# Low parts of the key/value weights on VectorE, between pieces of the dt chain

**Trace summary.** How to read it: one execution, slowest core, us unless ns; L and a number is a source line. 1 busy time by engine, 2 the same in 40 slices (tenths; PEclk the granted TensorE clock), 3 DMA queues, 4 the chain that set the end, 5 groups by cost and what they waited for, 6 DMA issues and landing times.

```text
span 2051.1 us, 40312 instructions
## 1 busy us (share of the span) xinstructions
PE 1977.6 (96%) x13942; PEld 1894.3 (92%) x13942; DVE 1183.1 (58%) x2065; ACT 826.9 (40%) x1521; POOL 867.0 (42%) x568
## 2 busy tenths in 40 slices
PE   3999999999999999998999999999889999999998
PEld 2999999999999999988999999999789999999986
DVE  6445544544454344384888888888922557563433
ACT  6444444444433333344666666666611212000011
POOL 5788887888777777460000000000112323332800
PEclk9999999999999999999999999999999999999999
DMA  5232323323221212256756666666864895744131
GB/s 143 68 119 83 116 95 116 102 98 117 93 72 51 82 52 71 71 155 220 219 177 211 204 215 187 187 207 189 260 202 147 257 252 186 270 155 165 51 103 73
DMA packets 343732, 299.51 MB, mean 146 GB/s; under 512 B 19751, under 2 KB 306071, under 8 KB 342609
## 3 DMA queue, kind: packets, MB, share of 16 engines
q1 hardware_dynamic: 269266, 201.14, 32.7%
q10 hardware_dynamic: 74410, 97.68, 14.1%
HBM read 222.50 MB, written 76.49 MB: 146 GB/s over the span
## 4 chain that ended last, share of the span: by engine, by line
PE 89%; DVE 5%; DMA 2%; POOL 1%; issue 1%; ACT 1%; SPq 0%; ACTq 0%; DVEq 0%; POOLq 0%
PE acc L212 33%; PE pm L1841 31%; PE acc L1841 8%; PE pm L2060 5%; PE pm L1948 3%; PE pm L1963 1%; PE pm L1980 1%; PE pm L1949 1%; PE pm L1946 1%; DVE arena L1462 1%; PE pm L1912 1%; PE pm L1926 1%; PE pm L1940 1%; DVE ulo L1604 1%; POOL slo L811 0%
## 5 line engine op out<-in xcount | busy, mean ns | idle before, releaser
L212 PE MATMUL acc<-uhi,whi 128*128 128x344 f32 x1560 | 517.8, 332 | 10.7 <-DVE wlo L1487 4.9
L212 PE MATMUL acc<-ulo,whi 128*128 128x344 f32 x1560 | 500.6, 321 | 0.0
L212 PE MATMUL acc<-uhi,wlo 128*128 128x344 f32 x1560 | 500.2, 321 | 0.0
L777 POOL TENSOR_TENSOR blo<-wraw,bhi 128x512 fp32r<-128x512 f32 x240 | 344.5, 1439 | 149.0 <-ACT bhi L879 149.0
L203 POOL TENSOR_SCALAR whi<-raw 128x1024 fp32r<-128x1024 f32 x33 | 43.9, 1331 | 847.1 <-DMA raw<-in_w_a_out 584.9
L212 PEld LDWEIGHTS acc<-uhi,whi 128*128 128x128 f32 x1560 | 295.8, 190 | 23.2 <-issue 15.6
L212 PEld LDWEIGHTS acc<-uhi,wlo 128*128 128x128 f32 x1560 | 295.2, 189 | 5.0 <-issue 4.1
L212 PEld LDWEIGHTS acc<-ulo,whi 128*128 128x128 f32 x1560 | 295.3, 189 | 0.0
L1841 PE MATMUL pm<-slo,bhi 128*128 128x258 f32 x960 | 272.2, 284 | 0.0
L1841 PE MATMUL pm<-shi,bhi 128*128 128x258 f32 x960 | 271.9, 283 | 0.0
L1841 PE MATMUL pm<-shi,blo 128*128 128x258 f32 x960 | 271.7, 283 | 0.0
(11 more groups left out here) (317 smaller groups left out, 4071.1 us busy)
## 6 DMA issues: line engine op xcount, KB each, us to landing
wraw<-in_w_in SPq DMA_DIRECT2D x80, 512.0 KB, 4.7
raw<-in_w_in SPq DMA_DIRECT2D x33, 512.0 KB, 4.9
stage<-s_g SPq DMA_DIRECT2D x32, 516.0 KB, 4.4
arena<-s_cs SPq DMA_DIRECT2D x32, 512.0 KB, 5.7
s_g<-stage ACTq DMA_DIRECT2D x24, 516.0 KB, 2.8
s_xbc<-room ACTq DMA_DIRECT2D x24, 512.0 KB, 2.7
raw<-in_w_mem_kv SPq DMA_DIRECT2D x16, 512.0 KB, 3.9
arena<-s_xbc SPq DMA_DIRECT2D x32, 256.0 KB, 4.7
```

What stands on the lines that cost most here:

```text
L212: mm = pe.matmul(out, w[r][:, k, :], a[:, k, c0:c0 + n], start=k == 0 and s == 0, stop=k == KT - 1 and s == 2)
L777: pool.tensor_tensor(slot(blo, j), source_of(b, j), slot(bhi, j).bitcast(F32), ALU.subtract).then_inc(b_split, 1)
```

**Timings so far.**

| What | us |
|---|---|
| median of 3 runs | 2051.57 |
| the profiled execution, time | 2052.81 |
| the profiled execution, span | 2051.1 |
| TensorE busy in the span | 1977.6 (96%) |
| VectorE busy | 1183.1 (58%) |
| GpSimd busy | 867.0 (42%) |
| ScalarE busy | 826.9 (40%) |

**Computes.**

```python
u = rmsnorm(x, norm_w)
proj = u @ w_in                                    # z, xBC, dt, q, gates ...
kv = rmsnorm(mem, mem_norm_w) @ w_mem_kv           # 256 x 1024 times 1024 x 2048
dt = softplus(sdt + dt_bias)
a  = -exp(a_log)
cs = cumsum(dt * a)                                # in chunks of 128 tokens
y, h_new = ssd_scan(xs, dt, a, bm, cm, h0)         # the main loop
```

**Change tried.** VectorE instead of GpSimd forms the low parts of all sixteen key/value tiles; they stand at fixed places between operations of the dt chain (`low_weight`). GpSimd has nothing to do in this stretch. ScalarE's order is changed to fit: the first read-out and the next high part stand before the SiLU of the tips and the exponentials, and the exponential `dd` stands after two turns of three and not after three. SyncE issues the second, third and fourth key/value load before the small loads, and the last ones in other places among the stores of `cs` and `dd`. TensorE does the first three products before a transpose that stood behind the first.

```diff
@@ SyncE
             sp.wait_ge(multiplied, 2 * NJ * PAIRS)
+            load_w(sp, kv_tile(0, 1), kv_src(1))
+            load_w(sp, kv_tile(0, 2), kv_src(2))
             for n in range(2):
                 sp.wait_ge(c_saved[n], 16 * (XP + (KT if n else 0)))
             for i, s in enumerate(f_saved):
                 sp.wait_ge(s, 16 * FP * (2 if i == 3 else 1))
-            load_w(sp, kv_tile(0, 1), kv_src(1))
-            load_w(sp, kv_tile(0, 2), kv_src(2))
+            load_w(sp, kv_tile(1, 0), kv_src(3))
...
-            with sp.Fori(1, 5) as i:
+            for j in range(1, 3):
+                load_w(sp, kv_tile(1, j), kv_src(3 + j))
+            with sp.Fori(2, 4) as i:
                 for j in range(3):
                     load_w(sp, kv_tile(i, j), kv_src(i * 3 + j))
             sp.wait_ge(cs_ready, 1)
...
-            load_w(sp, kv_tile(5, 0), kv_src(15))
+            load_w(sp, kv_tile(4, 0), kv_src(12))
             sp.wait_ge(dd_ready, 2)
             sp.dma_start(s_dd, dd[0:HEADS, :, :]).then_inc(cs_saved, 16)
+            load_w(sp, kv_tile(4, 1), kv_src(13))
+            load_w(sp, kv_tile(4, 2), kv_src(14))
             sp.wait_ge(cs_saved, 80)
...
+            load_w(sp, kv_tile(5, 0), kv_src(15))
             load_cs(0, 0)
@@ GpSimd
-            def low_w(t):
-                pool.wait_ge(w_high[t[1]], t[0] + 1)
-                pool.tensor_tensor(wlo[t[1]][:], raw[t[1]][:], whi[t[1]][:].bitcast(F32), ALU.subtract).then_inc(w_split[t[1]], 1)
-            with pool.Fori(0, 5) as i:
-                for j in range(3):
-                    low_w(kv_tile(i, j))
-            low_w(kv_tile(5, 0))
@@ ScalarE
+            act.wait_ge(u_low, 8 * STEPS + 2 * (NM // P))
+            kv_turn(0, 0)
             act.wait_ge(tip_step, 8)
...
-            for i in range(3):
+            for j in range(1, 3):
+                kv_turn(0, j)
+            for j in range(3):
+                kv_turn(1, j)
+            act.wait_ge(dt_ready, 1)
+            act.activation(dd[0:HEADS, 0, :], da[0:HEADS, QT:], ACT.Exp).then_inc(dd_ready, 1)
+            with act.Fori(2, 4) as i:
                 for j in range(3):
                     kv_turn(i, j)
-            act.wait_ge(dt_ready, 1)
-            act.activation(dd[0:HEADS, 0, :], da[0:HEADS, QT:], ACT.Exp).then_inc(dd_ready, 1)
@@ VectorE
+            def low_weight(t):
+                dve.wait_ge(w_high[t[1]], t[0] + 1)
+                dve.tensor_tensor(wlo[t[1]][:], raw[t[1]][:], whi[t[1]][:].bitcast(F32), ALU.subtract).then_inc(w_split[t[1]], 1)
+            low_weight(kv_tile(0, 0))
             for m in range(NM // P):
...
+            for j in range(1, 3):
+                low_weight(kv_tile(0, j))
             dve.wait_ge(tip_step, 4)
...
+            low_weight(kv_tile(1, 0))
             dve.wait_ge(dt_exp, 2)
...
             step(dve.tensor_tensor(zz, zz, expo, ALU.mult))
+            low_weight(kv_tile(1, 1))
...
                 step(dve.scalar_tensor_tensor(csv, csv, 1.0 / (2 * n + 1), expo, ALU.add, ALU.mult))
+                if n == LOG1P_TERMS - 3:
+                    low_weight(kv_tile(1, 2))
+            low_weight(kv_tile(2, 0))
             step(dve.scalar_tensor_tensor(csv, csv, 1.0, zz, ALU.add, ALU.mult))
...
             dve.tensor_scalar(da, dtv, aneg, None, ALU.mult).then_inc(dt_ready, 1)
+            low_weight(kv_tile(2, 1))
...
             dve.tensor_copy(dd[H, 1, :], dtv[H, QT:]).then_inc(dd_ready, 1)
+            low_weight(kv_tile(2, 2))
...
+            low_weight(kv_tile(3, 0))
             dve.memset(hT, 0.0).then_inc(h_added, 1)
+            for j in range(1, 3):
+                low_weight(kv_tile(3, j))
+            for j in range(3):
+                low_weight(kv_tile(4, j))
+            low_weight(kv_tile(5, 0))
             dve.wait_ge(dec_in, 16 * 2)
@@ TensorE
-            kv_product(kv_tile(0, 0), 0)
+            for j in range(3):
+                kv_product(kv_tile(0, j), 0)
             pe.wait_ge(tip_step, 9)
             pe.transpose(pm[1][0:64, 0:P], bcx.rearrange("p t b -> p (t b)"), ident[:]).then_inc(par_turned, 1)
-            for j in range(1, 3):
-                kv_product(kv_tile(0, j), 0)
```

More of the change, by code:

```diff
@@ L1035, in _, with kv_turn @@
                 high_w(kv_tile(0, j))
+            def kv_turn(i, j):
+                keep_kv(kv_tile(i, j), i * 3 + j)
+                high_w(kv_tile(i + 1, j))
+            act.wait_ge(u_low, 8 * STEPS + 2 * (NM // P))
+            kv_turn(0, 0)
             act.wait_ge(tip_step, 8)
@@ L1044, in _ @@
             act.activation(aneg, alog, ACT.Exp).then_inc(dt_exp, 1)
[L1045 to L1048, removed]
-            for i in range(3):
+            for j in range(1, 3):
[5 more added lines that the diff above has]
+            with act.Fori(2, 4) as i:
                 for j in range(3):
                     kv_turn(i, j)
-            act.wait_ge(dt_ready, 1)
-            act.activation(dd[0:HEADS, 0, :], da[0:HEADS, QT:], ACT.Exp).then_inc(dd_ready, 1)
-            for j in range(3):
-                kv_turn(3, j)
             kv_turn(4, 0)
@@ L1484, in _ @@
             dve.tensor_tensor(dec_xdt, dec_x, dec_dd[:, :, 1, :], ALU.mult).then_inc(dec_ready, 1)
-            t = main_tile(0, 0)
-            dve.wait_ge(w_high[0], t[0] + 1)
-            dve.tensor_tensor(wlo[0][:], raw[0][:], whi[0][:].bitcast(F32), ALU.subtract).then_inc(w_split[0], 1)
+            low_weight(main_tile(0, 0))
             dve.wait_ge(pre_turned, 1)
@@ L1577, in inverse_root @@
                 dve.tensor_tensor(rs2, rs2, nw2, ALU.mult).then_inc(rs2_step, 1)
[L1578 to L1582, removed]
             def dve_group(c, g, last=False):
@@ L1591, in dve_group @@
                 if not last:
-                    low_main(c if g < GROUPS - 1 else c + 1, (g + 1) % GROUPS)
+                    low_weight(main_tile(c if g < GROUPS - 1 else c + 1, (g + 1) % GROUPS))
                 outputs(c, g)
```

**Predicted.** TensorE was taken to bound the kernel nearly everywhere (96% busy). About 13 us of waits and lower clock won, less 3 us of late low parts, gave about 10 us: 2042 us, between 2038 and 2048 us.

**Outcome.** Faster: a run takes 0.57% less time than it did.

The changed kernel takes 2040.86 us (median of 6 runs, 2038.56 to 2043.13) against 2051.94 us (6 runs of the kernel before, in the same rounds). The ratio is 0.9943, with a 95% interval of 0.9930 to 0.9956: about 11.7 us faster.

What follows compares the result with a forecast made beforehand.

Steps and rivals of the forecast that it cites:

- What could be won: Key/value stretch on TensorE: 9.6 us of waits plus lower clock, about 1.7 us after each long wait; about 13 us at most.
- What stands against it: Middle of the dt chain: four or five products find low parts 0.5 to 1 us late in VectorE's order, about 3 us.
- How much sooner the chain ends: VectorE's dt chain: slow steps shrink some 15 us together, seven or eight low parts in between cost about 9 us.
- That the load would wait only for its buffer: First main weight: its load no longer waits behind cs and dd; low part ready about when the last key/value product ends.
- That the terms add up: TensorE's path: 13 us won less 3 us of late low parts, about 10 us, carried to the end.
- the change removes most of the causes: Key/value stretch: the change removes most causes of the waits and lower clock, about 13 us at most.
- The other side: VectorE, blocked by ScalarE's high parts, exposes 1.22 us before 13 products, 16 us; about 2055 us; slower by over 0.2%: 0.07.

**Why the prediction was right.**

The forecast was 2042 us, between 2038 and 2048; the time is 2040.86 us, 11.7 us below before by the ratio of 0.9943. The main cause: with GpSimd idle, VectorE's dt chain is no longer held up. Eight of its steps take 3.66 us where they took 14.12, the cumulative sum ends 14.0 us earlier (903.48 and not 917.50 us), and SyncE, whose new order lets it use that, loads the first main weight at 919.98 us and not at 928.56. With the whole change in place and GpSimd given sixteen subtractions that nothing needs, the kernel takes 2059.74 us, 18.9 us more.

- **What could be won.** The forecast took 9.6 us of waits of TensorE (2.9 before a transpose, 1.8 for low parts, 4.9 before the first main weight) and 3.4 us of lower clock behind the two long ones. That was right. In the trace after, the 2.9 and the 4.9 are zero. The granted clock of before was 0.83 from 880 to 890 us, 0.87 from 930 to 940 and 0.96 from 940 to 950, which is 1.7 + 1.3 + 0.4 us; in these stretches it is now 1.00, the higher of its two levels (2.4 GHz). In both cases it had fallen behind a wait of TensorE, and with the waits the loss went too. A part of the first wait was GpSimd's doing as well: three steps for the tips on VectorE took 5.41 us beside its subtractions and take 1.32 now, and with the low parts moved alone the wait before the transpose was 1.6 us and not 2.9.
- **What stands against it.** The forecast was 3 us of low parts that come late in VectorE's order, at four or five products. It is 1.6 us at three (1.0, 0.4 and 0.2). The sum with the measured terms is 9.6 + 3.4 - 1.6 = 11.4 us; the stretch from the dt tile's first matmul to the second main weight's is 10.9 us shorter. The forecast of 10 us was a little low because of this term.
- **How much sooner the chain ends.** The forecast was about 15 us saved on slow steps and 9 us spent on low parts in between, so 6 us. Measured: the chain ends 14.0 us sooner. The steps from the reciprocal to the end of the series and the one behind it, 25.2 us before (1.80, 1.86, 2.50, 2.38, 14.12, 2.50), take 7.0 us after, of which the reciprocal has the same 1.80; and only four low parts, 4.9 us, stand between the reciprocal and the scan, where the forecast had seven or eight. This term was mis-sized, but it hardly reaches the time: the load of the first main weight goes out 0.09 us after its buffer is free, so that a chain that ended somewhat later should have cost nothing. No run tried that. That the load would wait only for its buffer, and the low part come about when the last product ends, the forecast had said; TensorE goes from one to the other without a wait.
- **That the terms add up.** The forecast summed waits as if each could be won by itself. For the whole change that held, for its parts it does not. With only the transpose put behind the third product, the wait of 2.9 us went and one of 5.0 us for the fourth tile's low part came; ratio 1.0001. With only the move to VectorE the ratio is 0.9980, with only the new orders 0.9975: 4.1 and 5.1 us, not 11.7. The move brings the early cumulative sum, but in the old order of SyncE twelve weight loads stand before its store, which goes out at 913.04 us though the sum is ready at 904.55. The forecast said "the change removes most of the causes" and did not see that much of the gain needs the move and the load order together: without the load order the rest of the change gives 0.9970. So the sum came out because every piece was there at once, and not because its terms stand alone.
- **The other side.** It was to be 13 products that each wait 1.22 us for their low part. Three waits came, 1.6 us. VectorE mostly had a low part ready in time, since the chain's steps between two of them are short while GpSimd is idle. With GpSimd kept busy beside the whole change, TensorE waits 10.9 us for key/value low parts in eight waits, and the kernel takes 2059.74 us: a loss as on this side, but from GpSimd's work and not, as the forecast had it, from waiting for ScalarE's high parts.

The Trainium skill bears on the main cause: in "SBUF — State Buffer", section "SBUF: two separate sides", it says that VectorE and GpSimd share a pair of ports to SBUF which one of them holds for a whole instruction while the other is blocked, when VectorE's operation uses both ports, or has two SBUF inputs and GpSimd's operation reads SBUF. The trace of before agrees: GpSimd's subtractions, which read SBUF, took 2.5 us each there (12.69 over 5), and of the eight steps of the series, which take 0.43 us undisturbed, the median took 2.51 us, about one subtraction.

What stays open: which of ScalarE's and TensorE's new places gives the 2 to 4 us that they seem to be worth together was not tried apart, and the runs do not size that gain better than this.

**What to carry to other kernels.**

Elementwise work that is split between VectorE and GpSimd need not go faster than on VectorE alone: before splitting it, compare one step's time in a stretch where the other engine is idle with its time where it is busy (here 0.43 and 2.5 us). A result that comes earlier is worth nothing until every in-order queue behind it, here SyncE's loads, is put in an order that can use it. Price a wait by what would end next if it were gone: removing the first wait of a stretch alone moved it, removing the cause of all of them paid.

**What the runs showed of the hardware.**

How the slowdown falls on the two engines depends on the lengths of what they run. Beside the chain's short steps GpSimd's subtractions took 2.5 us where they take 2.4 alone, while the steps went from 0.43 to 2.5 us: VectorE paid nearly all. Where VectorE's and GpSimd's subtractions of 128x1024 alternated, both paid: one took 3.05 us on VectorE (1.22 alone) and 3.35 us on GpSimd (16.73 over 5). Not every operation is touched: a memset of 128x2048 on VectorE took 1.76 us beside a subtraction on GpSimd in the kernel before, and 1.76 us without one in the kernel after.

Sixteen subtractions of 128x1024 on GpSimd, needed by nobody, cost the kernel 18.9 us: about 10 in waits of TensorE and, by estimate from the granted clock of 0.66, 0.83 and 0.66 in three stretches of 10 us, about 8.5 because TensorE ran slower behind these waits. And an engine that waits for another reason can leave VectorE alone by chance: with only the new orders, ScalarE's wait of 7.46 us left GpSimd without work, and the same eight steps took 7.85 us and not 14.12.
